# Halving the copies, turns and scalings between a core's own projections

### Which function is being tuned?

```python
def cross_attn(hn, memn, wq, wk, wv, wo):
    q = (hn @ wq).reshape(B, T, XA_HEADS, XA_DH) * (XA_DH ** -0.5)
    k = (memn @ wk).reshape(B, M, XA_HEADS, XA_DH)
    v = (memn @ wv).reshape(B, M, XA_HEADS, XA_DH)
    s = jnp.einsum('bqhd,bmhd->bhqm', q, k).astype(jnp.float32)
    p = jax.nn.softmax(s, axis=-1).astype(v.dtype)
    o = jnp.einsum('bhqm,bmhd->bqhd', p, v).reshape(B, T, XA_HEADS * XA_DH)
    return o @ wo
...
        h = h + jnp.concatenate([o_gla, o_nsa], axis=-1) @ w_out[l]
        h = h + cross_attn(rms_norm_2(h, norm_xattn[l]), rms_norm_2(mem, norm_mem[l]),
                           xa_wq[l], xa_wk[l], xa_wv[l], xa_wo[l])
        h = h + peer_ffn(rms_norm_2(h, norm_ffn[l]), peer_wq[l], peer_subkeys[l], peer_down[l], peer_up[l])
```

### Which lines change?

Both halves of 128 columns are copied, turned and scaled one by one, with a semaphore step each, into PSUM banks of their own. The weights of three projections (`xa_wq`, `xa_wo`, `peer_wq`) are stored with the even blocks of 128 rows first, so that the next projection does the four blocks of the first half, then those of the second. The norm's sum over partitions, which stood before the projection, stands within it. The turning of the memory is spread otherwise: two tiles before and two after the turn of `xq`, two between the turns of `qk`, eight after the scores, two after the turn of the exponentials. The scores' product starts with the first half of `qkT`.

```diff
-            def own_project(pe, s0, lhsT, bank):
+            EVEN_FIRST = tuple(range(0, KD, 2)) + tuple(range(1, KD, 2))
+
+            def own_project(pe, s0, lhsT, bank, order=tuple(range(KD)), before=None):
 
                 for i in range(4):
                     slab = own_landed_wait(pe, s0 + i)
+                    if before is not None:
+                        before(i)
                     for kk in range(2):
-                        k = 2 * i + kk
+                        at, k = 2 * i + kk, order[2 * i + kk]
...
+            def turn_half(pe, rows_, banks, c):
+
+                return pe.matmul(psum[:, banks[c], c * P:(c + 1) * P], rows_[:, c * P:(c + 1) * P], ident[:, :],
+                                 start=True, stop=True)
...
                 dve.wait_ge(own_used, slabs)
-                dve.tensor_tensor(xo[:, :], xo[:, :], psum[:, bank, 0:256], ALU.add).then_inc(O_["x_ready"], 1)
+                for c in range(2):
+                    half = slice(c * P, (c + 1) * P)
+                    dve.tensor_tensor(xo[:, half], xo[:, half], psum[:, bank, half], ALU.add).then_inc(O_["x_ready"], 1)
...
-                def turn_raw(self, pe, bank):
-                    pe.wait_ge(O_["x_ready"], self.n + 1)
-                    turn_rows(pe, xo, bank).then_inc(O_["turned"], 1)
+                def turn_raw(self, pe, banks):
+                    for c in range(2):
+                        pe.wait_ge(O_["x_ready"], self.done + 1 + c)
+                        turn_half(pe, xo, banks, c).then_inc(O_["turned"], 1)
...
                 keep_warm(pe, 2, 1)
-                att_norm.turn_raw(pe, 7)
-                keep_warm(pe, 1, 1)
-                att_norm.sum(pe, 6)
+                att_norm.turn_raw(pe, ATT_TURNED)
...
-                att_norm.wait_ready(pe)
-                own_project(pe, S_WQ, own_hT, 0)
-                turn_memory(0)
-                pe.wait_ge(O_["rows_copied"], 1)
-                turn_rows(pe, xq, 2).then_inc(O_["rows_turned"], 1)
-                turn_memory(1)
-                pe.wait_ge(O_["rowsT_ready"], 1)
+                def query_ready(i):
+                    if i == 1:
+                        att_norm.sum(pe, 6)
+                    elif i == 2:
+                        att_norm.wait_ready(pe, 1)
+
+                att_norm.wait_ready(pe, 0)
+                own_project(pe, S_WQ, own_hT, 0, EVEN_FIRST, query_ready)
+                turn_memory(0, 0)
+                for c in range(2):
+                    pe.wait_ge(O_["rows_copied"], 1 + c)
+                    turn_half(pe, xq, XQ_TURNED, c).then_inc(O_["rows_turned"], 1)
+                turn_memory(0, 1)
                 for i in range(4):
                     slab = own_landed_wait(pe, S_WK + i)
                     for c in range(2):
+                        if i == 0:
+                            pe.wait_ge(O_["rowsT_ready"], 1 + c)
...
-                pe.wait_ge(M_["ready"], 2 + 2)
-                turn_memory(2)
                 for i in range(2):
                     pe.wait_ge(X_["qk_copied"], i + 1)
...
                     mm.then_inc(X_["qk_turned"], 1)
-                turn_memory(3)
-                pe.wait_ge(X_["qkT_ready"], 2)
+                    if i == 0:
+                        turn_memory(1, 0)
                 for k in range(KD):
+                    if k % 4 == 0:
+                        pe.wait_ge(*((X_["qkT_ready"], 1) if k == 0 else (X_["qk_copied"], 2 + 1)))
                     mm = pe.matmul(psum[:, 0, 0:T], qkT[:, k, :], memT[:, k, :], start=(k == 0), stop=(k == KD - 1))
                 mm.then_inc(A_["s_done"], 1)
+                pe.wait_ge(M_["ready"], 2 + 1)
+                for n in (2, 3):
+                    for part in range(2):
+                        turn_memory(n, part)
                 pe.wait_ge(A_["exp_ready"], NG + 1)
                 for t in range(NT):
                     mm = pe.transpose(psum[:, 1 + 5 * t, 0:P], xs[:, t * P:(t + 1) * P], ident[:, :])
                 mm.then_inc(A_["t_done"], 1)
-                pe.wait_ge(M_["ready"], 2 + 4)
+                turn_memory(1, 1)
                 pe.wait_ge(A_["pT_ready"], NG + 2)
                 for k in range(KD):
+                    if k == 4:
+                        pe.wait_ge(M_["ready"], 2 + 4)
...
-                pe.wait_ge(O_["rows_copied"], 2)
-                turn_rows(pe, xo_, 6).then_inc(O_["rows_turned"], 1)
-                pe.wait_ge(O_["rowsT_ready"], 2)
-                own_project(pe, S_WO, lambda k: head(oT[:, k % 2, :], k // 2), 0)
-                ffn_norm.turn_raw(pe, 2)
-                ffn_norm.sum(pe, 3)
+                for c in range(2):
+                    pe.wait_ge(O_["rows_copied"], 3 + c)
+                    turn_half(pe, xo_, XV_TURNED, c).then_inc(O_["rows_turned"], 1)
+
+                def out_ready(i):
+                    if i % 2 == 0:
+                        pe.wait_ge(O_["rowsT_ready"], 3 + i // 2)
+
+                own_project(pe, S_WO, lambda k: head(oT[:, k % 2, :], k // 2), 0, EVEN_FIRST, out_ready)
+                ffn_norm.turn_raw(pe, FFN_TURNED)
...
-                ffn_norm.wait_ready(pe)
+                ffn_norm.wait_ready(pe, 0)
                 pe.wait_ge(O_["constants_landed"], 16 * N_CONSTANTS)
-                query(0, range(KD))
+                query(0, range(0, 2))
+                ffn_norm.sum(pe, 3)
+                query(0, range(2, KD))
```

More of the change, by code:

```diff
@@ L1213, in own_project @@
                                            slab[:, kk * D + q * 256:kk * D + (q + 1) * 256],
-                                           start=(k == 0), stop=(k == KD - 1))
+                                           start=(at == 0), stop=(at == KD - 1))
                     mm.then_inc(own_used, 1)
+            def turn_half(pe, rows_, banks, c):
+                return pe.matmul(psum[:, banks[c], c * P:(c + 1) * P], rows_[:, c * P:(c + 1) * P], ident[:, :],
+                                 start=True, stop=True)
             def turn_rows(pe, rows_, bank, eye=None):
@@ L1233, in __init__ @@
                     self.n, self.gain_at = O_n["norms"], gain_at
+                    self.done, self.parts = (0, 1, 3, 5)[self.n], (1, 2, 2, 1)[self.n]
                     O_n["norms"] += 1
                 def square(self, act):
-                    act.wait_ge(O_["x_ready"], self.n + 1)
+                    act.wait_ge(O_["x_ready"], self.done + self.parts)
                     act.activation(junk[:, :], xo[:, :], ACT.Square, scale=D ** -0.5,
@@ L1263, in turn, with gain @@
                     turn_rows(pe, xo, bank, diag_own[:, :]).then_inc(O_["turned"], 1)
-                def turn_raw(self, pe, bank):
-                    pe.wait_ge(O_["x_ready"], self.n + 1)
-                    turn_rows(pe, xo, bank).then_inc(O_["turned"], 1)
+                def turn_raw(self, pe, banks):
+                    for c in range(2):
+                        pe.wait_ge(O_["x_ready"], self.done + 1 + c)
+                        turn_half(pe, xo, banks, c).then_inc(O_["turned"], 1)
                 def wait_root(self, eng):
                     eng.wait_ge(O_["rooted"], self.n + 1)
-                def gain(self, dve, bank):
-                    dve.wait_ge(O_["turned"], self.n + 1)
+                def gain(self, dve, *banks):
                     by_tile = gains[:, self.gain_at, :].rearrange("p (q c) -> p c q", c=2)
                     for c in range(2):
+                        bank = banks[c % len(banks)]
+                        if c < self.parts:
+                            dve.wait_ge(O_["turned"], self.done + 1 + c)
                         o = dve.tensor_tensor(hT[:, c, :].rearrange("p (q r) -> p q r", q=NQ),
@@ L1278, in gain, with wait_ready @@
                                               by_tile[:, c, :].unsqueeze(2).to_broadcast([P, NQ, TO]), ALU.mult)
-                    o.then_inc(O_["ready"], 1)
-                def wait_ready(self, eng):
-                    eng.wait_ge(O_["ready"], self.n + 1)
+                        if c >= 2 - self.parts:
+                            o.then_inc(O_["ready"], 1)
+                def wait_ready(self, eng, part=None):
+                    eng.wait_ge(O_["ready"], self.done + (self.parts if part is None else part + 1))
             ff = ExitStack()
@@ L1435, in build @@
             mix_norm, att_norm = OwnNorm(2), OwnNorm(3)
+            ATT_TURNED = (7, 5)
             W2_BANK = (0, 1, 2, 0, 1, 0, 1)
@@ L2184, in _ @@
                 own_add(dve, 2, N_OWN_W2 + 4)
-                att_norm.gain(dve, 7)
+                att_norm.gain(dve, *ATT_TURNED)
                 att_norm.mean(dve, 6, XD ** 0.5)
@@ L2205, in build @@
             ffn_norm = OwnNorm(5)
+            FFN_TURNED, XQ_TURNED, XV_TURNED = (2, 1), (2, 6), (6, 7)
+            MEMORY_BANK = (4, 5, 4, 7)
+            turned_half = lambda banks, c: psum[:, banks[c], c * P:(c + 1) * P]
             head = lambda v, h: v[:, h * TO:(h + 1) * TO]
@@ L2212, in _, with turn_memory @@
             def _(pe):
```

(76 more changed lines are left out.)

### What did one profiled run look like?

The page is one execution under the profiler, slowest core; times in us unless marked ns, Lnnn a source line. Parts: engine busy times, 40 slices in busy tenths (PEclk is TensorE's granted clock), DMA queues, the critical chain, the costliest instruction groups (busy, mean ns, idle before and its releaser), DMA issues.

```text
span 747.8 us, 11369 instructions; the slowest of 8 cores (737.5 to 747.8 us)
## 1 busy us (share of the span) xinstructions
PE 662.0 (89%) x4870; PEld 556.5 (74%) x4870; DVE 482.8 (65%) x670; ACT 315.5 (42%) x388; POOL 82.8 (11%) x116
## 2 busy tenths in 40 slices
PE   8999999999999999999999999999999998143333
PEld 7998878899999999988888888887999675000001
DVE  3685787876777857667978777455666112874444
ACT  4545666344557765445444454433455111010000
POOL 1300006002000000000000000103120001533320
PEclk9999999999999999999999999999999978655555
DMA  8665555433323345557787986588797991799995
GB/s 253 207 211 174 186 184 195 170 113 113 121 106 113 122 161 170 189 194 225 235 267 255 305 286 230 175 279 268 259 273 237 330 344 71 226 338 344 345 342 210
DMA packets 24770, 165.03 MB, mean 221 GB/s; under 512 B 3213, under 2 KB 3765, under 8 KB 5648
## 3 DMA queue, kind: packets, MB, share of 16 engines
q1 hardware_dynamic: 18960, 128.05, 51.2%
q0 software_dynamic: 5744, 36.25, 14.4%
q10 hardware_dynamic: 16, 0.01, 0.0%
HBM read 164.16 MB, written 0.14 MB: 220 GB/s over the span
## 4 chain that ended last, share of the span: by engine, by line
PE 57%; DMA 21%; DVE 14%; ACT 6%; issue 2%; SPq 0%; POOL 0%; ACTq 0%; DVEq 0%
PE psum L167 14%; PE psum L168 14%; PE psum L169 14%; DMA ring<-in_w_stream 11%; DMA own_ring<-in_experts,expert 7%; DVE wL L163 6%; ACT wH L155 4%; DMA own_late_l<-in_experts,last_half 3%; PE psum L1212 2%; PE psum L1007 1%; DVE own_ring L2601 1%; PE psum L2258 1%; PE psum L190 1%; PE psum L1021 1%; DVE gate L1716 1%
## 5 line engine op out<-in xcount | busy, mean ns | idle before, releaser
L163 DVE TENSOR_TENSOR wL<-ring,wH 128x2048 fp32r<-128x2048 f32 x85 | 194.7, 2290 | 105.5 <-ACT wH L155 105.1
L155 ACT ACTIVATE wH<-ring 128x2048 fp32r<-128x2048 f32 x84 | 160.8, 1914 | 176.1 <-DMA ring<-in_w_stream 94.4
L167 PE MATMUL psum<-in_parts,wH 128*128 128x256 f32 x296 | 84.9, 287 | 0.3 <-DVE wL L163 0.3
L190 PE MATMUL psum<-in_parts,wH 128*128 128x512 f32 x352 | 84.5, 392 | 0.0
L168 PE MATMUL psum<-in_parts,wH 128*128 128x256 f32 x296 | 83.8, 283 | 0.0
L169 PE MATMUL psum<-in_parts,wL 128*128 128x256 f32 x296 | 83.8, 283 | 0.0
L190 PEld LDWEIGHTS psum<-in_parts,wH 128*128 128x128 f32 x352 | 64.7, 188 | 12.4
L167 PE MATMUL psum<-wH,in_parts 128*128 128x512 f32 (+1 forms) x176 | 64.7, 368 | 0.2 <-DVE wL L163 0.2
L168 PE MATMUL psum<-wL,in_parts 128*128 128x512 f32 (+1 forms) x176 | 63.6, 361 | 0.0
L169 PE MATMUL psum<-wH,in_parts 128*128 128x512 f32 (+1 forms) x176 | 63.5, 361 | 0.0
L167 PEld LDWEIGHTS psum<-in_parts,wH 128*128 128x128 f32 x296 | 56.8, 192 | 1.2 <-DVE wL L163 0.5
(11 more groups left out here) (523 smaller groups left out, 1299.9 us busy)
## 6 DMA issues: line engine op xcount, KB each, us to landing
ring<-in_w_stream SPq DMA_DIRECT2D x85, 1024.0 KB, 6.1
own_ring<-in_w_own SPq DMA_DIRECT2D x12, 1024.0 KB, 11.0
ring<-in_w_own SPq DMA_DIRECT2D x4, 1024.0 KB, 14.0
own_beside<-in_w_own SPq DMA_DIRECT2D x3, 1024.0 KB, 10.6
own_late_h<-in_w_own SPq DMA_DIRECT2D x3, 1024.0 KB, 10.6
w<-in_cmp_w POOLq DMA_DIRECT2D x2, 1024.0 KB, 12.6
x<-in_w_own SPq DMA_DIRECT2D x2, 1024.0 KB, 12.6
own_at_w<-in_w_own SPq DMA_DIRECT2D x2, 1024.0 KB, 8.3
```

Source lines behind the costliest of these rows:

```text
L155: act.activation(wH[:, slot, :], ring[:, slot, :], ACT.Copy).then_inc(hi_ready, 1)
L163: dve.tensor_tensor(wL[:, slot, :], ring[:, slot, :], wH[:, slot, :].bitcast(F32), ALU.subtract).then_inc(split_ready, 1)
L167: pe.matmul(out_, lhs[0], rhs[0], start=start, stop=False)
L190: return pe.matmul(psum[:, bank + c, :], weights_of(slot, KD)[0][:, k, c * P:(c + 1) * P], in_parts[:, k, :, :].rearrange("p a t -> p (a t ...
```

### What were the times without the change?

| what | value |
|---|---|
| median of 3 runs | 744.46 us |
| the profiled execution: its own time | 749.56 us |
| its span, slowest core (core 0) | 747.8 us |
| spans of the other cores | 737.5 to 744.1 us |
| PE, DVE, ACT, POOL busy over the span | 89%, 65%, 42%, 11% |
| 600 to 622 us: PE busy, PE clock, DMA share | 19.57 us, 0.76, 0.91 |
| 622 to 629 us: the same | 5.93 us, 0.81, 0.01 |
| 629 to 637 us: the same | 6.70 us, 0.81, 0.01 |
| 637 to 690 us: the same | 16.41 us, 0.53, 0.93 |
| 690 to 748 us: the same | 20.89 us, 0.50, 0.86 |
| first gather of experts' rows issued at | 636.83 us |

### Did it help?

Change in run time: -0.26%.

The changed kernel takes 742.91 us (median of 12 runs), the one before in the same runs 744.58 us. The ratio is 0.9974, 95% interval 0.9965 to 0.9982: 1.9 us faster (1.3 to 2.6). The forecast was 741.9 us, 740.9 to 743.4. Three of these executions (822.3, 821.3 and 759.85 us), in which two or four cores had a lower mean TensorE clock than the others, are in the medians but not in the ratio.

What follows compares the result with a forecast made beforehand. The prediction took latency to bound each core's own chain, no engine being saturated. Its terms, 0.7 + 0.55 + 0.25 + 0.3 + 1.05 - 0.2 = 2.65 us saved, gave 741.9 us, between 740.9 and 743.4.

Steps and rivals of the forecast that it cites:

- its gain reaches the end: After the own chain: gathers start when the experts are known, so the 2.65 us gain should pass to the end nearly whole.
- the chain does not wait for its weights: Own chain, 585 to 637 us: weights are not what it waits for, the DMA share being 0.01 from 622 us on.
- Scores: Ahead of the scores' product: turning qk at once, two tiles between, cuts 2.51 us to about 1.45, saving 1.05.
- A return of 0.2 us in the softmax's wait: Eight memory tiles, 1.1 to 1.4 us, fill the softmax's wait of 1.11 us and overrun it by perhaps 0.2.
- the way to end slower: Memory tiles and copy delay the exponentials by over 1 us, TensorE's clock drops: about 746.3 us; slower by over 0.2%: 0.04.
- Seam ahead of the output projection: Between value and output projections: 1.86 us with gaps becomes about 1.15 in halves, saving 0.7 us.
- Seam ahead of the attention query: Before the attention query: two keep-warm products hold TensorE up to 589.85 us, so only 0.25 us comes off.
- Seam ahead of the key weights' product: Before the key weights' product: two memory tiles stand behind the turn, so 0.3 us is saved.
- Second norm's seam: After the output projection: same shape as the seam before it, 0.7 us saved less 0.15 for the norm's sum within the projection.

### Why the forecast time was in range and the gain smaller than forecast

The main cause of the measured outcome: each core's own chain between the first block's end and the experts' gathers is 2.00 us shorter at full TensorE clock (35.97 instead of 37.97 us), and it reaches the end as 1.9 us (1.3 to 2.6), so whole as far as the interval tells. That the end follows the chain is shown by a run in which products added on TensorE made the chain 7.88 us longer and the kernel 8.1 us (6.5 to 9.6). About half of the 2.00 us is the memory's schedule (memory tiles turned at other places, the scores' product started with half of its operand): alone it shortens the chain by 1.04 us. The copies, turns and scalings in halves, with the norms' sums within the projections, give 0.81 alone, and 0.15 need both.

Point by point:

- **That the chain is a line of steps that wait for each other, and that its gain reaches the end** was right, by both traces and the added products.
- **That the chain does not wait for its weights, as the DMA share is 0.01 from 622 us on** held before the change and barely after it. That share was read on a core with a granted clock of 0.81, whose chain was 7 us longer. After the change one core of eight, the slowest, got a slab of the experts' query weights 0.08 us too late; with a chain 0.5 us shorter, five did.
- **Scores: 1.05 us from turning `qk` at once and starting with the first half of `qkT`** was nearly right: 0.96. Four memory tiles of 0.59 us left the chain, two came in at 0.22. In part this was luck: from the end of the key weights' product to the start of the scores' product core 3 at full clock took 2.26 us and not 2.51, and takes 1.30 and not 1.45, and the two errors cancel.
- **A return of 0.2 us in the softmax's wait** did not come. At full clock the eight tiles take about 1.04 us and fit into the 1.08 us between the maximum and the turn of the exponentials. That stretch kept its length, and the stretch after it even lost 0.09 us. Nor did the clock drop across the reordered waits, as the forecast had named it for the way to end slower: all eight cores kept a granted clock of 1.00 over the chain.
- **Seam ahead of the output projection (the steps between the value product and it), 0.7 us** was mis-sized: 0.37. The whole seam was read as 1.86 us from a core with a granted clock of 0.81; at full clock it is 1.75. The half steps were then set too low: ScalarE's copy of 128 columns takes 0.364 us, not 0.29 (that was VectorE's), the half turn 0.50 and not 0.45, and there is an issue gap of 0.14 us ahead of the projection. The Trainium skill, page "VectorE: DVE Perf Modes", section "The TRN2 errata", gives ops from PSUM to SBUF a fixed term, 172 cycles at 1.2 GHz for ScalarE and 120 at 0.96 GHz for VectorE, plus one cycle per column where no faster mode applies. This trace agrees on the slope, 474 to 364 ns and 425 to 292 ns from 256 to 128 columns, where an estimate by the page's terms is 357 to 250 and 392 to 258; the fixed terms are higher here, by about 115 and 34 ns, and the measurement decides.
- **Seam ahead of the attention query, 0.25 us, held up by the keep-warm products**: TensorE was held up by them as said (0.64 us in the chain), yet the seam fell by 0.55, since behind them the turn fell from 0.63 to 0.27 us and the gain's product from 0.50 to 0.30.
- **Seam ahead of the key weights' product, 0.3 us** was nearly right: 0.37, and only together with the memory's schedule. With the halves alone, where four memory tiles stand there instead of two, it is 0.22.
- **Second norm's seam, 0.7 less 0.15 for the sum**: the seam gave 0.56, but the sum took 0.45.
- **The step that failed most** is the price of the norm's sum (over partitions, a product of one column on TensorE) inside a projection. The forecast charged 0.15 us once and nothing for the first of the two. Both cost 0.45, together 0.90. With the sums put ahead of the projections, the query projection went from 4.18 back to 3.73 us and its seam from 1.22 to 1.39. So the two norm seams as the change does them, halves and inner sum together, give 0.10 and 0.11 us, not 0.8.

With the measured terms the forecast's sum is 0.37 + 0.11 + 0.10 + 0.37 + 0.96 + 0.09 = 2.00 us instead of 2.65. The forecast held because its errors partly cancel: it was too hopeful by 0.75 us for the sums and by 0.56 for two seams and the scores, and too cautious by 0.66 at the first seam, in the softmax and ahead of the key product.

Open is why a sum of two passes costs 0.45 us inside a running projection. The trace shows 0.15 us more for the 16 products ahead of it (1.07 us where an even share of 3.66 would be 0.92) and 0.31 us for the sum itself; no run takes these two apart. It is no wait for its operand: on core 3 ScalarE was done with the squares at 590.84 us, and the sum began at 592.03 in the timeline. The small differences in kernel time between the versions with and without the sums inside are within their intervals; only the chain tells them apart.

### What carries over to other kernels?

When a copy between two engines is cut in two, price the half by a row of the same engine at the same size: here a half cost 77% of the whole on ScalarE and 69% on VectorE, so a seam of three steps fell by 0.37 us of 1.75, not by half. A tiny product moved from a wait into a busy stream of others is not free: look where the squares (or whatever it needs) become ready, and put it there. And read the sizes from a core at the clock of the usual run; the slowest core of one profiled execution may be the odd one. Look also at how long ahead of its use each slab of weights lands: here a stream on which nothing had waited had no time to spare on one core once the chain was 2 us shorter.

### What did the runs show that was not expected?

- In the profiled execution of the kernel before, two of eight cores fell from a granted clock of 1.00 (2.4 GHz) to 0.81, which lies between TensorE's two levels of 1.2 and 2.4 GHz, at about 589.6 us. Core 1 kept it over the rest of its chain; core 0 had 0.50 from 611.2 to 614.6 us in between. Their chains were 43.71 and 45.10 us instead of 37.97. Why they fell is open: TensorE had been busy without a break, but core 3 had been so too and stayed at 1.00. None of the 40 cores in the five other profiled executions had a lower clock over its chain: their chains differ by 0.1 us at most within a kernel, but for those that wait for weights.
- The next bound is the weights' stream, which no term of the chain had shown, and the change has just reached it. On core 3, the slowest, the third slab of `peer_wq` was issued at 599.44 us and landed 23.4 us later, at 622.84, which is when TensorE starts to load from it (the transfer's issue, its time to landing, and the loads):

```profile
599.44 0.33 SPq L1198 DMA_DIRECT2D own_late_h<-in_w_own  x1
...
DMA to landing us min/median/max: 23.4/23.4/23.4
...
622.84 0.38 PEld L2475 LDWEIGHTS psum<-own_late_h,own_hT 128*32 128x32 f32 x16
```

  That explains its 36.06 us against 35.97 on the others, where the slab had landed 1.0 us or more ahead. With the norms' sums ahead of the projections, a chain 0.5 us shorter, five of eight cores waited for this slab and lost 0.1 to 1.5 us, the DMA share being near 1 almost up to it (on core 4 0.86 in the microsecond to 622 us). In that run the slab landed 31.0 to 33.9 us after the core's own first add. So what a still shorter chain brings should be set by the cores that get their weights late, not by the length of the chain; no run has tested a remedy.
- The eight memory turns in the softmax's wait and the copies beside them cost the chain nothing: on core 3 VectorE's copy of 0.69 us runs from 605.72 to 606.41 us, and the next work of the chain on VectorE is due at 606.84.
